# A hybrid decoder step on one core: the head cut into token blocks, index gathers held back, decays and betas computed in another stage

## The edit

1. In the head each token block is squared, rooted, scaled, transposed and split by itself, with one instruction for four transposed tiles. The gain is applied in the scaling from a copy of `pre_norm` broadcast to all partitions by a new load (`pre_b`), no longer in the split.
2. The first two weight tiles are loaded ahead of the narrow tile's weights and the convolution state. TensorE projects the first halves of the first two tiles between the transposes of the last blocks, and the five narrow tiles follow the third tile.
3. GpSimd's first index gathers also wait for the narrow tile's weights.
4. The decays' and betas' operations on VectorE and ScalarE go ahead of and between the first search steps, and their four small matmuls after the eighth of the 32 search tiles.
5. Some semaphores are shared (renamed), with their counts shifted; those edits are left out below.

```diff
-            for t in range(TT):
-                sp.dma_start(x_nat[:, t, :], x_prompt[0, tok(t), :]).then_inc(x_in[t], 16)
-            sp.dma_start(x_nat[0:NS, TT, :], x_sample.rearrange("b s d -> (b s) d")).then_inc(x_in[TT], 16)
-            sp.dma_start(wa[:, :, 0:80], w_in_v[:, :, C_KI:C_KI + 80]).then_inc(wa_in, 16)
-            sp.dma_start(wa[:, :, 80:96], w_in_v[:, :, C_AB:C_AB + 16], ).then_inc(wa_in, 16)
-            sp.dma_start(st_nat, state_conv[0].rearrange("b j c -> (b j) c")).then_inc(st_in, 16)
-            sp.dma_start(conv_s[0, :, 0:2, :], state_conv[0, :, 1:3, :]).then_inc(cv_out, 16)
+            sp.dma_start(x_nat[:, 0, :], x_prompt[0, tok(0), :]).then_inc(blk_in[0], 16)
+            sp.dma_start(pre_b, pre_norm[0:1, :].broadcast_to([P, D])).then_inc(pre_in, 16)
+            for t in range(1, TT):
+                sp.dma_start(x_nat[:, t, :], x_prompt[0, tok(t), :]).then_inc(blk_in[t], 16)
+            sp.dma_start(x_nat[0:NS, TT, :], x_sample.rearrange("b s d -> (b s) d")).then_inc(blk_in[TT], 16)
...
             for u in range(2):
                 load(u, w_in_v[:, :, C_Q + P * u:C_Q + P * u + P])
+            sp.dma_start(wa[:, :, 0:80], w_in_v[:, :, C_KI:C_KI + 80]).then_inc(wa_in, 16)
+            sp.dma_start(wa[:, :, 80:96], w_in_v[:, :, C_AB:C_AB + 16], ).then_inc(wa_in, 16)
+            sp.dma_start(st_nat, state_conv[0].rearrange("b j c -> (b j) c")).then_inc(st_in, 16)
+            sp.dma_start(conv_s[0, :, 0:2, :], state_conv[0, :, 1:3, :]).then_inc(cv_out, 16)
             in_loads(0, 0, C_Q, 2)
...
             pool.wait_ge(off_done, 1)
+            pool.wait_ge(wa_in, 32)
             for b in range(NS):
                 if b == 2:
-                    pool.wait_ge(parT_ps, 22)
+                    pool.wait_ge(parT_ps, 19)
...
-                        m = te.matmul(pj[1][0:n, 0, 96 * t:96 * t + 96], hT[:, k, xs, tok(t)], wa16[:, ws, k, :],
+                        m = te.matmul(mb[0][0:n, 96 * t:96 * t + 96], hT[:, k, xs, tok(t)], wa16[:, ws, k, :],
                                       start=(k == 0 and e == 0), stop=(k == KT - 1 and e == 2))
                 if t == TT:
                     m.then_inc(ab_ps, 1)
...
-            for t in range(6):
-                if t < 5:
-                    n = TOK[t]
-                    pe.wait_ge(x_scaled, t + 1)
-                    for q in range(4):
-                        e = 4 * t + q
-                        if e >= 4:
-                            pe.wait_ge(xT_sb, e - 2)
-                        for u in range(4):
-                            k = 4 * q + u
-                            m = te.transpose(mb[q][:, u * P:u * P + n], x_nat[0:n, t, k * P:k * P + P], ident[0:n, 0:n])
+            def x_T(t):
+                n = TOK[t]
+                pe.wait_ge(x_scaled, t + 1)
+                for q in range(4):
+                    if t and (t < TT or q == 0):
+                        pe.wait_ge(xT_sb, 4 * t + q - 3)
+                    for u in range(4):
+                        k = 4 * q + u
+                        dst = mb[q][:, u * P:u * P + P] if t < TT else mb[0][:, k * NS:k * NS + NS]
+                        m = te.transpose(dst, x_nat[0:n, t, k * P:k * P + P], ident[0:n, 0:n])
+                    if t < TT or q == 3:
                         m.then_inc(parT_ps, 1)
-                if t:
-                    pe.wait_ge(xT_sb, 4 * t + 1)
-                    ab_tile(t - 1)
+
+            def project_half(pair, slot, half):
+                for k in range(KT):
+                    for ws, xs in ((0, 0), (0, 1), (1, 0)):
+                        m = te.matmul(pj[pair][:, half, 0:HALF], wsp[:, slot, ws, k, :],
+                                      hT[:, k, xs, half * HALF:half * HALF + HALF],
+                                      start=(k == 0 and ws + xs == 0), stop=(k == KT - 1 and ws == 1))
+                if half:
+                    m.then_inc(proj_done, 1)
+            for t in range(3):
+                x_T(t)
+            pe.wait_ge(w_lo, 1)
+            pe.wait_ge(xT_sb, 12)
+            project_half(0, 0, 0)
+            x_T(3)
+            pe.wait_ge(w_lo, 2)
+            project_half(1, 1, 0)
+            x_T(4)
+            pe.wait_ge(xT_sb, 17)
+            project_half(0, 0, 1)
+            project_half(1, 1, 1)
...
-            def tiles_b(i, first):
-                for u in range(1 if first else 0, 4):
+            def tiles_b(i, us):
+                for u in us:
                     pe.wait_ge(w_lo, 4 * i + (u + 1))
-                    if not (first and u < 2):
-                        pe.wait_ge(proj_evac, 4 * i + (u - 1))
+                    pe.wait_ge(proj_evac, 4 * i + (u - 1))
                     project(u % 2, u % 2, hT)
-            pe.wait_ge(w_lo, 1)
-            project(0, 0, hT)
+            tiles_b(0, (2,))
+            pe.wait_ge(wa_lo, 1)
+            for t in range(5):
+                ab_tile(t)
+            tiles_b(0, (3,))
             pe.wait_ge(st_in, 16)
             for c in range(24):
                 m = te.transpose(mb[2 + c // 12][:, 24 * (c % 12):24 * (c % 12) + 24], st_nat[:, c * P:c * P + P],
...
-            tiles_b(0, True)
             with pe.Fori(1, 5) as i:
-                tiles_b(i, False)
+                tiles_b(i, range(4))
...
-            with pe.Fori(0, 8) as i:
+            def tiles_c(i):
                 for u in range(4):
                     pe.wait_ge(w_lo, 4 * i + (G_C + u + 1))
                     pe.wait_ge(proj_evac, 4 * i + (G_C + u - 1))
                     project(u % 2, u % 2, hT)
                     count(4 * i + (u + 2))
+            with pe.Fori(0, 2) as i:
+                tiles_c(i)
+            pe.wait_ge(dec_v, 1)
+            te.matmul(mb[2][:, 0:32], tri_le[:, :], gv[:, 0, 0:32], start=True, stop=True)
+            te.matmul(mb[2][:, 32:64], ones[:, :], gv[:, 0, 0:32], start=True, stop=True).then_inc(dec_ps, 1)
+            with pe.Fori(2, 8) as i:
+                tiles_c(i)
...
-            pe.wait_ge(dec_v, 1)
-            te.matmul(mb[2][:, 0:32], tri_le[:, :], gv[:, 0, 0:32], start=True, stop=True)
-            te.matmul(mb[2][:, 32:64], ones[:, :], gv[:, 0, 0:32], start=True, stop=True).then_inc(dec_ps, 1)
             for n in range(16):
                 head_sums(n)
...
+            sc.activation(cols[:, 62:63], eps_c, ACT.Sqrt)
+
+            def square(t):
                 n = TOK[t]
-                act.wait_ge(x_in[t], 16)
+                act.wait_ge(blk_in[t], 16)
                 if t:
                     act.wait_ge(sq_done, t)
                 sc.activation(junk[0:n, :], x_nat[0:n, t, :], ACT.Square, accum_out=ssq[0:n, t:t + 1]).then_inc(sq_done, 1)
-            act.wait_ge(mean_sq, 1)
-            sc.activation(rs_x, rs_x, ACT.Sqrt).then_inc(rms, 1)
+
+            def root(t):
+                act.wait_ge(mean_sq, t + 1)
+                sc.activation(rs_x[:, t:t + 1], rs_x[:, t:t + 1], ACT.Sqrt).then_inc(rms, 1)
+
+            def x_top(t):
+                for q in range(4 if t < TT else 1):
+                    act.wait_ge(parT_ps, 4 * t + q + 2)
+                    if t < TT:
+                        sc.activation(hT[:, 4 * q:4 * q + 4, 0, tok(t)], mb[q][:, :].rearrange("p (k n) -> p k n", k=4),
+                                      ACT.Copy, scale=X_SC).then_inc(x_hi, 1)
+                    else:
+                        sc.activation(hT[:, :, 0, tok(t)], mb[0][:, 0:P].rearrange("p (k n) -> p k n", k=KT),
+                                      ACT.Copy, scale=X_SC).then_inc(x_hi, 1)
 
             def hi(slot, arrived, freed, i=None):
...
+            square(0)
+            root(0)
+            square(1)
+            root(1)
+            square(2)
+            x_top(0)
+            root(2)
+            square(3)
+            x_top(1)
+            hi(0, 16, None)
+            x_top(2)
+            root(3)
+            square(4)
+            root(4)
+            hi(1, 16, None)
+            x_top(3)
+            x_top(4)
             act.wait_ge(wa_in, 32)
             sc.activation(wa16[:, 0, :, :].rearrange("p k n -> p (k n)"), wa.rearrange("p k n -> p (k n)"), ACT.Copy,
-                          scale=W_SC).then_inc(x_hi, 1)
-            hi(0, 16, None)
-            hi(1, 16, None)
-            for e in range(20):
-                t, q = divmod(e, 4)
-                n = TOK[t]
-                act.wait_ge(parT_ps, e + 2)
-                for u in range(4):
-                    m = sc.activation(hT[:, 4 * q + u, 0, tok(t)], mb[q][:, u * P:u * P + n], ACT.Copy,
-                                      scale=g_pre[:, 4 * q + u:4 * q + u + 1])
-                m.then_inc(x_hi, 1)
-            act.wait_ge(mean_sq, 2)
-            sc.activation(ki_r, ki_s, ACT.Sqrt).then_inc(rms, 1)
-            act.wait_ge(kiT_ps, 1)
-            sc.activation(kIT[:, 0:NP], mb[0][:, :], ACT.Copy).then_inc(kiT_sb, 1)
-            sc.activation(kIT[:, NP:T], mb[1][:, 0:NS], ACT.Copy).then_inc(kiT_sb, 1)
```

(189 more changed lines are left out.)

2 lines of the change are left out of this document (1 added, 1 removed).

## The program it belongs to

```python
h = rmsnorm(x, pre_g)
(qa, ka, va, qi, ki, wi, za, qkv_b, a_b, b_b, zb, ga, gb) = split_proj(jnp.einsum('btd,dn->btn', h, w_in_l))
ki = rmsnorm(ki, idx_kg)
o_a = attend(qa, ka, va, qi, wi, ki)       # top-256 of the indexer's scores; the sampled tokens use a paged cache
y_a = jnp.einsum('btc,cd->btd', o_a * jax.nn.silu(za), w_pa_l)
conv_out, new_buf = causal_conv(qkv_b, conv_buf, conv_w_l)
qb, kb, vb = jnp.split(conv_out, [hk, 2 * hk], axis=-1)      # qb, kb are then L2-normalised by head
g = -jnp.exp(a_log_l.astype(f32)) * jax.nn.softplus(a_b.astype(f32) + dt_bias_l.astype(f32))
beta = jax.nn.sigmoid(b_b.astype(f32))
o_b, ssm_new = gated_delta_chunked(qb, kb, vb, g, beta, ssm0)
y_b = jnp.einsum('btc,cd->btd', o_b * jax.nn.silu(zb), w_pb_l)
merged = jax.nn.sigmoid(ga) * y_a + jax.nn.sigmoid(gb) * y_b
x = x + rmsnorm(jnp.einsum('btd,de->bte', merged, w_o_l), post_g)
```

## Where the time went without the edit

| | |
|---|---|
| time, median of 3 runs (lowest, highest) | 2014.22 us (2008.2, 2018.63) |
| the profiled execution's own time | 2013.09 us |
| span of the profile | 2011.3 us |
| TensorE matmul busy | 1825.3 us (91%) |
| TensorE weight load busy | 1543.9 us (77%) |
| VectorE busy | 897.0 us (45%) |
| ScalarE busy | 602.3 us (30%) |
| GpSimd busy | 227.0 us (11%) |
| chain that ended last, TensorE's share | 75% (59% the projection matmuls, line 544) |

### One profiled run, no edit

The page is one execution under the profiler, slowest core; times in us unless marked ns, Lnnn a source line. Parts: engine busy times, 40 slices in busy tenths (PEclk is TensorE's granted clock), DMA queues, the critical chain, the costliest instruction groups (busy, mean ns, idle before and its releaser), DMA issues.

```text
span 2011.3 us, 37098 instructions
## 1 busy us (share of the span) xinstructions
PE 1825.3 (91%) x15484; PEld 1543.9 (77%) x15484; DVE 897.0 (45%) x1725; ACT 602.3 (30%) x1014; POOL 227.0 (11%) x290
## 2 busy tenths in 40 slices
PE   3999989979999999789977999999989769999996
PEld 2888866877888888677666888888877458888885
DVE  4422235213467788765312344444443555542224
ACT  6212235221223223134346322222222242322232
POOL 7500003750000000020310000000002200000000
PEclk8999989988999999899989999999999889999998
DMA  6333330432333333322331122222235425453343
GB/s 209 95 106 86 101 107 28 128 108 58 100 104 84 104 96 92 84 70 58 87 86 43 48 55 55 58 72 58 58 82 146 141 75 158 139 155 107 92 122 144
DMA packets 306629, 190.98 MB, mean 95 GB/s; under 512 B 12639, under 2 KB 293472, under 8 KB 304802
## 3 DMA queue, kind: packets, MB, share of 16 engines
q1 hardware_dynamic: 267046, 153.72, 27.9%
q10 hardware_dynamic: 33588, 23.14, 3.6%
q0 software_dynamic: 5888, 12.60, 2.1%
HBM read 170.59 MB, written 19.03 MB: 94 GB/s over the span
## 4 chain that ended last, share of the span: by engine, by line
PE 75%; DVE 10%; ACT 5%; POOL 4%; issue 3%; SPq 1%; DMA 1%; ACTq 0%; DVEq 0%; POOLq 0%
PE pj L544 59%; POOL UB L452 4%; PE mb L832 2%; PE mb L825 2%; DVE wsp L1287 2%; ACT wsp L980 1%; PE pj L782 1%; DVE idx L1372 1%; PE mb L841 1%; DVE hT L1310 1%; PE pj L717 1%; PE mb L699 1%; PE mb L895 1%; SPq L318 1%; PE mb L883 1%
## 5 line engine op out<-in xcount | busy, mean ns | idle before, releaser
L544 PE MATMUL pj<-hT,wsp 128*128 128x260 f16 x8832 | 1067.3, 276 | 8.7 <-ACT kIT L1003 3.1
L544 PEld LDWEIGHTS pj<-hT,wsp 128*128 128x128 f16 x8832 | 864.9, 99 | 164.1 <-issue 27.8
L1287 DVE SCALAR_TENSOR_TENSOR wsp<-raw,wsp 128x2048 f16<-128x2048 f32 x124 | 284.1, 2291 | 296.4 <-ACT wsp L980 294.0
L544 PE MATMUL pj<-UB,wsp 128*128 128x260 f16 x2304 | 266.3, 275 | 9.0 <-DVE UB L1744 5.8
L980 ACT ACTIVATE wsp<-raw 128x2048 f16<-128x2048 f32 x124 | 236.1, 1904 | 122.5 <-DMA raw<-in_w_pb_dram 89.7
L544 PEld LDWEIGHTS pj<-UB,wsp 128*128 128x128 f16 x2304 | 224.0, 97 | 46.6 <-DVE UB L1744 7.3
L452 POOL DMA_INDIRECT UB<-in_cache_kidx_dram,off_i x128 | 141.9, 1109 | 289.0 <-PE mb L626 230.2
L544 PE MATMUL pj<-UA,wsp 128*128 128x260 f16 x768 | 93.0, 279 | 4.2 <-DVE idx L1774 4.2
L544 PEld LDWEIGHTS pj<-UA,wsp 128*128 128x128 f16 x768 | 76.0, 99 | 18.8 <-issue 5.3
L1003 ACT ACTIVATE UA<-pj 128x520 f32 (+1 forms) x28 | 16.8, 601 | 220.1 <-PE pj L544 181.5
L1676 DVE COPY UA<-mb 128x512 f32<-128x512 f32 x48 | 33.2, 692 | 102.7 <-PE mb L832 102.7
(11 more groups left out here) (394 smaller groups left out, 1766.6 us busy)
## 6 DMA issues: line engine op xcount, KB each, us to landing
raw<-in_w_in_dram SPq DMA_DIRECT2D x92, 1024.0 KB, 5.6
raw<-in_w_o_dram SPq DMA_DIRECT2D x16, 1024.0 KB, 6.1
idx<-in_state_ssm_dram ACTq DMA_DIRECT2D x32, 256.0 KB, 2.9
raw<-in_w_pa_dram SPq DMA_DIRECT2D x16, 512.0 KB, 4.7
raw<-in_w_pb_dram SPq DMA_DIRECT2D x16, 512.0 KB, 5.8
gates<-kIT ACTq DMA_DIRECT2D x16, 260.0 KB, 2.0
idx<-gates SPq DMA_DIRECT2D x16, 260.0 KB, 2.9
UA<-in_x_prompt_dram SPq DMA_DIRECT2D x4, 1024.0 KB, 10.7
```

The lines of the kernel that those rows point to most:

```text
L544: m = te.matmul(pj[pair][:, half, 0:HALF], wsp[:, slot, ws, k0 + k, :], rhs[:, k, xs, half * HALF:half * HALF + HALF], start=(k == 0 and w ...
L1287: ve.scalar_tensor_tensor(out=wsp[:, slot, 1, :, :].rearrange("p k n -> p (k n)"), in0=raw[:, slot, :, :].rearrange("p k n -> p (k n)"), s ...
```

## Timing with the edit

New time over old: 0.9912, so faster.

| | before | after |
|---|---|---|
| time, median of 6 runs each (lowest, highest) | 2014.03 us (2008.19, 2018.63) | 1996.07 us (1993.65, 2000.01) |
| ratio after / before, 95% interval | | 0.9912 (0.9899 to 0.9925) |
| the profiled execution's own time, its span | 2013.09, 2011.3 us | 1996.97, 1995.2 us |

The account below looks back on a forecast made before the run. TensorE's order was taken to set the end, through delays in the first 110 us or near 1040 us. Head 6 + decays 8 - small work 2 = 12 us, so 2002 us; predicted 2001 us, range 1985 to 2013.

Parts of the forecast that it names:

- the head: Start of the kernel: tile 3 ends near 102.5 us against 108.4 before, a gain of 6 us.
- the decays: Ahead of the head sums near 1040 us: moving the decay chain beside the threshold search gains 8 us.
- small work: Beside the threshold search: about 2 us of small matmuls and vector steps given back, an estimate.
- the five narrow tiles: In the head: all five small tiles come between projections, 2.5 x 4.28 = 10.7 us.
- the earlier start: In the head: the first projection starts 27 us earlier, but the gain is only 6 us.
- the first half: In the head: the first half projection, needing only blocks 0 to 2, starts at about 35.6 us, an estimate.
- the last two blocks' transposes: In the head: they come between projections and take 4.5 us.
- the four tiles' projections: In the head: four weight tiles at 10.84 us each, 43.4 us on TensorE.
- the allowance of 3.5 for waits and a cold clock: In the head's sum: 3.5 us allowed for short waits and a cold clock.
- The wait ahead of the fifth tile: End of the head: 2.4 us, because tile 4's remainder is queued on VectorE behind the state copies.
- Holding the gathers back: Index gathers: nothing needs the late ones sooner, so holding them back should be free.
- The slow gain row: In the head: gain row, read 128 times, arrives slowly; a head 22 us longer gives 2024 us; slower overall 0.06.

## Looking back

### Why the prediction was right, and where its sizes were off

The prediction was that the kernel gets about 12 to 13 us faster (2001 us), 6 from the head, 8 from the decays, less 2 of small work. It became 18 us faster (2014.03 to 1996.07), by the two mechanisms named: TensorE waited less in the head and no longer ahead of the head sums. What the two parts gave and what was lost behind them came out otherwise than in the sum, and in part it cancelled.

- **The main cause, first part: the head.** The prediction said that projecting halves (one weight tile with one half of the token columns) between the last blocks' transposes lets TensorE start early, but that the five narrow tiles then come on its path, so that only part of the earlier start (27 us by its estimate) is kept. That is what happened: the first half starts at 32.9 us instead of a first projection at 62.5, and the fifth tile 11.5 us earlier, the K and V transposes behind it 8.7 us earlier. With all blocks transposed first and the two tiles projected afterwards, everything else as in the changed kernel, those transposes came 7.8 us later again and the time rose from 1996.07 to 2005.90 us. With the splits back in instructions of 128 columns they came 2.9 us later. So the reordered loads and the wider instructions without halves in the gap keep little of the head's gain. Not tried were the narrow tiles in that gap, and the load order or the root by block alone. With the decays put back, the new head alone took 2005.64 us, 8.8 less than the kernel before.
- **The main cause, second part: the decays.** The prediction said 8 us. From the last value product of the sampled tokens to the head sums 15.8 us passed before and 7.8 after, and so too with the decays alone moved in the old kernel (7.8; 2007.15 us, 7.3 less than before) or put back in the new one (15.8). But the step did not keep all of it: those value products, just ahead, took 23.3 to 23.6 us in all six traces with the decays moved and 20.5 and 20.6 in the two with late decays, so that about 5 us are left from the rank sums after the search to the head sums (199.3 to 199.9 us against 204.5 and 204.6). The prediction had no term for this, and why it goes with the move is not shown.
- **The head's term was too small.** It had the fifth tile start 5.8 us later (102.5) than measured (96.7). The first half was put at 35.6 us and came at 32.9; the last two blocks' transposes at 4.5 and took 2.85 (1.75 and 1.10); the narrow tiles at 10.7 and took 10.3; the four tiles' projections at 43.4 and took 43.0 at full clock; the allowance of 3.5 for waits and a cold clock was 2.9 (the first half took 7.54 us, with a granted clock of 0.50 up to 37 us, instead of 5.32, and 0.7 went to waiting for the last block's split). The state and key transposes and the wait behind them were put at 4.8 us together and took 4.8. The same 16 transposes had taken 3.65 us for the first block; the granted clock reads 1.00 beside both, so the rows don't show why the later ones were faster.
- **The wait ahead of the fifth tile was seen, its price was not.** The prediction counted 2.4 us. TensorE idled 2.5 us after small transposes, the granted clock fell to 0.50 and stayed there to 102 us. With that remainder made earlier there was no wait, the clock stayed at 1.00, and the K and V transposes came 4.7 us earlier. So the wait cost about twice its length. The Trainium skill, in "TensorE: Matmul & The Clock Gate", section "What's actually happening", says of this clock that "the default state is throttled, and activity releases the throttle". In this stretch the trace agrees: at 98 us the granted clock is 0.50 though TensorE is busy again, and it is back at 1.00 at 102 us. At the start of the span it differs: the rows read 1.00 from 10 to 15 us, where TensorE runs nothing.
- **The small work given back was too large.** 2 us were allowed for it. The first count of the search comes 0.6 us later behind the index products (33.8 us from the last index transposes to the first count, 33.2 before), and the search takes as long as before (360.8 us from the first count to the rank sums in both), although four matmuls and eight vector steps stand in it.
- **Holding the gathers back was called free, and was.** With the gathers started at once the kernel took 1998.01 us, with an interval that overlaps, and the first half projection started 0.1 us later.
- **The slow gain row that the prediction feared did not come.** The load landed 9.6 us after its issue, beside 6.9 to 15.7 us for the four token blocks, and the third tile followed the halves without a wait.
- **What the sum had not at all.** The wait for the last gathered index keys fell from 10.6 to 5.8 us, and 3.1 us were gained there. No one part of the change accounts for it: over all eight traces the wait was 10.5 to 10.9 us in five (among them the kernel before, the new head alone, and the changed kernel with the gathers started at once) and 5.8 to 7.2 us in three (among them the decays alone). What decides between the two is open. The sampled tokens' value products cost 3.0 us more, because the granted clock stays at 0.50 twice as long there (last section). A further 1.3 us were lost between the head sums and the recurrence: 74.5 us against 73.2. With the decays moved this stretch took 74.5 us in three traces and 70.5 in three, and the granted clock was at 0.50 for about 6 us behind its first wait in the changed kernel, for about 3 with the gathers started at once. That these terms nearly cancel is luck. Of the 4 us by which the spans differ more than forecast (16.1 against 12), 2.7 are the head's (8.7 up to the K and V transposes, against 6) and 1.4 the small work that took 0.6 us instead of 2.

### What to carry to other kernels

Work that an in-order engine does early is worth only the waiting that it fills: count all the work that must pass before a fixed later instruction, not how much earlier the first instruction starts. Look for a chain of short steps over several engines in front of a large consumer, and move it to where another engine's long work covers it; here that took away a wait of 8 us. Then look for what comes back elsewhere: in all six traces with that move the products just ahead took 3 us longer, at a lower granted clock. And after moving work, look at the first new wait of TensorE: here the clock made it cost about twice its length (4.7 us for 2.5).

### What the runs showed of the hardware beyond what was expected

- The same wait of TensorE ahead of the sampled tokens' value products ends in a clock of 0.50 in both traces, but lasts differently. Stretches of 7 and 6 us from the first small matmul behind the wait, the kernel before and then the changed one (columns as above):

```profile
1009.00:1016.00 7.00, 5.56 (x27) 4.54 (x28) 2.67 (x5) 2.85 (x5) 1.90 (x2) 0.52 0.34 93
1016.00:1022.00 6.00, 6.00 (x59) 5.54 (x56) 0.00 (x0) 1.17 (x2) 3.66 (x4) 1.00 0.79 223
```

```profile
997.00:1004.00 7.00, 5.70 (x27) 4.59 (x28) 2.52 (x5) 2.71 (x4) 1.89 (x2) 0.50 0.35 101
1004.00:1010.00 6.00, 6.00 (x32) 4.95 (x30) 0.00 (x0) 0.59 (x1) 1.89 (x2) 0.51 0.69 196
```

  The instructions and the waits are the same, 27 matmuls in the first stretch of each; then 59 against 32. In all six traces with the decays moved these products took 23.3 to 23.6 us, in the two with late decays 20.5 and 20.6. What holds the clock down longer was not tried, and stays open.
- A split of four transposed tiles took VectorE 680 ns as one instruction of 512 columns; as four of 128 columns it took 278 ns each with a constant as the factor, and 347 ns (the median) with a factor for each partition, as in the kernel before. Neighbours overlap: a block's 16 narrow ones took 3.18 us on the chain, its four wide ones 2.41.
